# A decoder layer on eight cores: the last two key steps run block by block, each pair of blocks normed behind it, weight splits issued one round further ahead, and the rotary key turned by one product and a second fold

## The chip, the cores and the metric

One Trainium2 chip. The same program runs on 8 cores (two dies, cores 0 to 3 and 4 to 7), each with its own inputs; no core talks to another. The metric is the device time of the slowest core in microseconds (us).

## The reference, cut to what matters

One post-norm layer on 512 tokens of width 2048: multi-head latent attention, layer norm, an MLP with squared ReLU, layer norm, all in float32.

```python
h = x @ w_in                                   # 512 x (512 + 512 + 64)
cq, ckv, k_rope = h[:, :512], h[:, 512:1024], h[:, 1024:]
cq, ckv = rms_norm(cq, q_norm), rms_norm(ckv, kv_norm)
q  = (cq @ w_uq).reshape(S, 16, 128 + 64)      # 16 heads: 128 plain, 64 rotary
kv = (ckv @ w_ukv).reshape(S, 16, 128 + 128)   # 16 heads: key, value
k  = concat([k_nope, rope(k_rope)])            # one rotary key for all heads
p  = softmax(causal(q @ k.T * 192 ** -0.5))
x  = layer_norm(ALPHA * x + (p @ v) @ w_o)
out = layer_norm(ALPHA * x + square(relu(x @ w1)) @ w2)
```

## The kernel before

**Work per core.** Each core owns 64 of the 512 tokens (16 of each block of 128) and does everything for them; the latents of all 512 keys (`ckv`) and the rotary key are computed on every core. All weights pass through every core: 171 chunks of 128 x 2048 float32 (1 MB), each of two *units* of 128 x 1024.

**Splits.** Products are done in float32r. `split(u)` makes a unit's high part on ScalarE (L376, a copy) and its low part on VectorE (L682, a subtraction), and TensorE multiplies high by high, high by low and low by high. `hi_made`, `lo_made` and `used` count units in one fixed order, which `early_order()` writes out for the first 46. A unit's two parts lie in a *part buffer*: 4 shared ones, and 7 more in places that are needed later; each split first waits until the unit that had the buffer before is `used`. `take_turns` deals out the buffers: the last four units before the values, uk 4 to uk 7, get those of uk 0, uk 3, kv 14 and kv 15.

**Loads.** The block `sp` (L325, L339) issues the chunks in order. There are 9 landing buffers and spare places; a chunk's issue waits until the chunk that had the place is split (`lo_made`) or until the spare place is free (scores made, probabilities transposed, and so on). In the range of 90 to 175 us these waits are, in order: the splits of units 39, 41, 43 and 45, `used` of uk 7, the splits of 47 and 49, the scores, the transposes, attention, and then, for `w_o`'s last four chunks, the splits of units 51, 53, 55 and 57. Units 46 to 53 are those of `w_uv`.

**Stages, with the units' names.**
1. *Latents.* `keys_step(k)`, k = 0 to 15 (unit kv k, L1007 and L1014): 3 products for each of four blocks of 128 tokens into banks 0 to 3, 2 for the rotary key into bank 4. Between them `query_step` (q), then six rounds `up_query_step` (uq), `fold_queries` (L997), `keys_step`.
2. *Key block* (about 83 to 121 us). `up_key_step(p)`, p = 0 to 7 (uk p, L980 to L982), turns the plain queries into latent space; ScalarE copies the rows out (`keep_latent_rows`, L435), TensorE turns them (`turn_latents(p)`, L1067), ScalarE and VectorE keep high and low (`keep_abs(p)`, L439 and L755). In between run key steps 13, 14 and 15. After step 15: `square_keys` (L448) for the four blocks, four copies from PSUM (L776), variance, root (L480) and inverse root (L691 to L695) for all four, the norm by VectorE (L781) and ScalarE (L453), 16 transposes (L1131), `keep_keys(f)` (L458, L760) four times. The rotary key is copied (L478), folded by a product (L1122), multiplied by cosine and sine on 64 partitions each (L786, L787), added (L789), and split (L498, L799).
3. *Attention.* Four groups of queries: `score(i)` (L1075 to L1077, L1163, L1164), `find_max(i)` (L813, L816, L821), `exp_scores(i)` (L512), `norm_probs(i)` (L825, L827), `transpose_probs(i)` (L1173), `keep_probs(i)` (L522, L834), `attend(i)` (L980 to L982), `keep_latents(i)` (L530, L842).
4. *Values* (w_uv): eight products per unit pair (L980 to L982), `keep_head_rows` (L558), `turn_heads` (L1213), then `w_o` with `residual` (L1235), layer norm, up, down, layer norm.

Engines run their instructions in program order; every hand-over is a semaphore. So the order in each engine's block is written out by hand, and that is what the change edits.

Of the kernel before, what the change touches and what calls it, by code (L numbers as in the profile page):

```python
# [64 lines left out]
T_IDENT, T_FOLD, T_MASK, T_COSQ, T_SINQ = 0, 128, 256, 384, 448  # L65
T_ROPE, T_LN, T_SEL = 512, 1024, 1056
# [38 lines left out]
def mla_mlp_program(nc, w_x, w_kv, w_q, w_uq, w_uk, w_uv, w_o, w_up, w_down, table_in, ln2_rows, out):  # L105
# [4 lines left out]
    with ExitStack() as ctx:  # L110
        ARENA = 57104 * 4
# [38 lines left out]
        kr_hi, kr_lo = sb("kr_hi", [P, S], f32r), sb("kr_lo", [P, 2, S], f32r)  # L150
# [12 lines left out]
        kr_rows = at("kr_rows", area_k + 10 * KB, [P, S])  # L163
        kr_cos, kr_sin = at("kr_cos", area_k + 12 * KB, [P, S]), at("kr_sin", area_k + 14 * KB, [P, S])
# [23 lines left out]
        ident, fold = table[:, T_IDENT:T_IDENT + P], table[:, T_FOLD:T_FOLD + OWN]  # L188
        turned_fold = table[:, T_FOLD:T_FOLD + P]
# [26 lines left out]
        kv_done, kv_kept = sem("kv_done"), sem("kv_kept")  # L216
# [5 lines left out]
        kv_normed_act, kv_normed_dve, kv_hi_made, kv_lo = sem("kv_normed_act"), sem("kv_normed_dve"), sem("kv_hi_made"), sem("kv_lo")  # L222
        kv_transposed, kv_t_hi, kv_t_lo = sem("kv_transposed"), sem("kv_t_hi"), sem("kv_t_lo")
        kr_kept, kr_folded, kr_turned = sem("kr_kept"), sem("kr_folded"), sem("kr_turned")
# [90 lines left out]
        def _(sp):  # L315
# [11 lines left out]
            for half in range(2):  # L327
                for n in range(2):
# [31 lines left out]
        def _(act):  # L360
# [30 lines left out]
            act.activation(cq_stat[1], cq_stat[0], ACT.Sqrt).then_inc(root_made, 1)  # L391
            act.wait_ge(scale_made, 1)
# [28 lines left out]
            for i in range(N_UQ):  # L421
                following = ("uq", 2 * i + 2) if i < N_UQ - 1 else ("uk", 0)
                split(UNIT_OF[following], UNIT_OF[following] + 1)
# [5 lines left out]
                split(UNIT_OF["kv", 8 + i])  # L429
# [12 lines left out]
            def square_keys(t):  # L442

                act.wait_ge(kv_done, t + 1)
# [5 lines left out]
            def norm_keys(t):  # L450

                latents = ckv_n[:, t, :]
                act.activation(latents, latents, ACT.Copy, scale=kv_stat[4][:, t:t + 1]).then_inc(kv_normed_act, 1)  # L453
# [7 lines left out]
            split(UNIT_OF["uk", 2], UNIT_OF["uk", 3])  # L461
# [3 lines left out]
            split(UNIT_OF["kv", 14])  # L465
# [11 lines left out]
            act.wait_ge(used, UNIT_OF["kv", 15] + 1)  # L477
            act.activation(kr_rows[:, :], bank[:, 4, :], ACT.Copy).then_inc(kr_kept, 1)  # L478
            act.wait_ge(var_made, 2)
            act.activation(kv_stat[1], kv_stat[0], ACT.Sqrt).then_inc(root_made, 1)  # L480
            keep_abs(3)
            keep_latent_rows(4)
            act.wait_ge(scale_made, 2)
            act.wait_ge(kv_kept, TT)
            norm_keys(2)
            norm_keys(3)
            keep_latent_rows(5)
            keep_keys(0)
            keep_abs(4)
            keep_keys(1)  # L490
            keep_latent_rows(6)
            keep_keys(2)
            keep_abs(5)
            keep_keys(3)
            keep_latent_rows(7)
            act.wait_ge(kr_turned, 3)
            for half in range(2):
                act.activation(kr_hi[OWN * half:OWN * half + OWN, :], kr_cos[0:OWN, :], ACT.Copy).then_inc(kr_hi_made, 1)  # L498
# [34 lines left out]
            split(2 * C_UV, 2 * C_UV + 1)  # L533

            act.wait_ge(kr_turned, 3)
# [46 lines left out]
            def swap_stats(n):  # L582
# [3 lines left out]
                act.wait_ge(var_made, 3 + n)  # L586
# [81 lines left out]
        def _(dve):  # L668
# [29 lines left out]
            link(dve.memset(kr_lo[:, :, :].bitcast(f32), 0.0))  # L698
# [13 lines left out]
            inv_root(cq_stat, 1)  # L712

# [29 lines left out]
            for i in range(N_UQ):  # L743
                following = ("uq", 2 * i + 2) if i < N_UQ - 1 else ("uk", 0)
                split(UNIT_OF[following], UNIT_OF[following] + 1)
# [4 lines left out]
                split(UNIT_OF["kv", 8 + i])  # L750
# [11 lines left out]

            turn_rotary(1)
            split(UNIT_OF["uk", 2], UNIT_OF["uk", 3])
            keep_rotary(0)
            split(UNIT_OF["kv", 14])
# [3 lines left out]
            split(*range(UNIT_OF["kv", 15], 2 * C_UV))  # L770
            keep_abs(2)
            for t in range(TT):
                dve.wait_ge(kv_squared, t + 1)
                if t == TT - 1:
                    variance(kv_stat, kv_stat[0], 1.0 / LORA, RMS_EPS)
                dve.tensor_copy(ckv_n[:, t, :], bank[:, t, :]).then_inc(kv_kept, 1)  # L776
            inv_root(kv_stat, 2)
            dve.wait_ge(scale_made, 2)
            dve.wait_ge(kv_kept, TT)
            for t in range(2):  # L780
                dve.tensor_scalar(ckv_n[:, t, :], ckv_n[:, t, :], kv_stat[4][:, t:t + 1], None, ALU.mult).then_inc(kv_normed_dve, 1)  # L781
# [597 lines left out]
```

## Time and profile before

| what | us |
|---|---|
| median of three timed runs | 597.92 (595.39 to 609.56) |
| the profiled execution | 595.18 |
| its span on the slowest core, core 5 | 593.4 |
| spans of the eight cores | 588.7 to 593.4 |
| busy in the span: TensorE, VectorE, ScalarE | 498.6, 476.4, 424.2 |
| read from HBM, per core | 179.93 MB |

"Busy" is the time in which an engine has an instruction in it; an idle time is shown in square brackets before the instruction that ends it, with the engine that released it. PEclk is the clock granted to TensorE as a share of full speed (2.4 GHz; the lower level is 1.2 GHz). The span is what the trace covers on one core; the profiled execution's own time is 1.8 us longer.

### The profile page before, as it was taken

What the parts mean: (1) busy time and instruction counts of PE and PEld (TensorE: products, weight loads), DVE (VectorE), ACT (ScalarE), POOL (GpSimd) and SP (SyncE); (2) the same over time, 40 slices, a digit from 0 to 9 for tenths busy, and PEclk for the clock granted to TensorE, in tenths of its full rate; (3) what the DMA queues carried; (4) which work ended last, traced back from release to release, by engine and by line L of the source; (5) the groups of instructions that cost most, each with busy time, mean ns of one, the idle gap of its engine ahead of it and who ended that gap; (6) DMA issues with size and microseconds to landing.
All of it is one profiled execution on the core that took longest, in us unless ns stands there. A gap on an engine that the chain in (4) does not pass through costs nothing.

```text
span 593.4 us, 6155 instructions; the slowest of 8 cores (588.7 to 593.4 us)
## 1 busy us (share of the span) xinstructions
PE 498.6 (84%) x2176; PEld 353.4 (60%) x2176; DVE 476.4 (80%) x544; ACT 424.2 (71%) x544; POOL 1.2 (0%) x6
## 2 busy tenths in 40 slices
PE   3899997989899938888888888888999998778773
PEld 2578885779886625555565565556566565445441
DVE  2668666877579977989888898888789998778786
ACT  3558677755498867777878778777698996666672
POOL 0000000000000000000000000000000000000000
PEclk9999999899899987999999999999899999999997
DMA  8999997420969999999999999999999999999980
GB/s 226 334 347 344 342 344 265 149 100 10 336 232 311 345 345 341 348 340 320 350 342 348 339 348 321 347 342 350 335 346 331 340 346 344 335 347 332 344 288 36
DMA packets 25526, 180.85 MB, mean 305 GB/s; under 512 B 2836, under 2 KB 2836, under 8 KB 3992
## 3 DMA queue, kind: packets, MB, share of 16 engines
q1 hardware_dynamic: 25496, 180.47, 89.4%
q8 instruction: 17, 0.28, 0.2%
q14 instruction: 13, 0.11, 0.1%
HBM read 179.93 MB, written 0.52 MB: 304 GB/s over the span
## 4 chain that ended last, share of the span: by engine, by line
PE 34%; DVE 31%; DMA 19%; ACT 11%; issue 4%; SPq 1%; ACTq 0%; DVEq 0%
DVE parts L682 24%; DMA raw<-w_down 11%; PE bank L989 9%; ACT parts L376 8%; PE bank L990 7%; PE bank L1007 6%; DMA spare<-w_down 6%; DMA raw<-w_q 3%; PE bank L1262 2%; PE bank L980 2%; PE bank L982 2%; PE bank L981 2%; PE bank L997 1%; PE bank L1014 1%; DVE hid_t L943 1%
## 5 line engine op out<-in xcount | busy, mean ns | idle before, releaser
L682 DVE TENSOR_TENSOR parts<-raw,parts 128x1024 fp32r<-128x1024 f32 x206 | 241.6, 1219 | 49.7 <-ACT parts L376 49.4
L376 ACT ACTIVATE parts<-raw 128x1024 fp32r<-128x1024 f32 x206 | 207.6, 1051 | 45.8 <-DMA raw<-w_down 18.7
L682 DVE TENSOR_TENSOR parts<-spare,parts 128x1024 fp32r<-128x1024 f32 x110 | 129.4, 1218 | 16.5 <-ACT parts L376 16.4
L989 PE MATMUL bank<-parts,h_t 128*128 128x512 f32 x256 | 113.2, 442 | 28.0 <-DVE parts L682 25.1
L989 PE MATMUL bank<-parts,hid_t 128*128 128x512 f32 x256 | 114.7, 448 | 21.7 <-DVE parts L682 21.2
L376 ACT ACTIVATE parts<-spare 128x1024 fp32r<-128x1024 f32 x110 | 111.8, 1052 | 18.1 <-DMA spare<-w_down 10.5
L990 PE MATMUL bank<-parts,hid_t 128*128 128x512 f32 x256 | 102.6, 401 | 0.0
L990 PE MATMUL bank<-parts,h_t 128*128 128x512 f32 x256 | 102.0, 398 | 0.0
L989 PEld LDWEIGHTS bank<-parts,hid_t 128*128 128x128 f32 x256 | 49.0, 192 | 72.1 <-DVE parts L682 59.6
L989 PEld LDWEIGHTS bank<-parts,h_t 128*128 128x128 f32 x256 | 48.9, 191 | 71.6 <-DVE parts L682 55.5
L990 PEld LDWEIGHTS bank<-parts,h_t 128*128 128x128 f32 x256 | 49.2, 192 | 6.9
L990 PEld LDWEIGHTS bank<-parts,hid_t 128*128 128x128 f32 x256 | 49.3, 193 | 6.6
L682 DVE TENSOR_TENSOR early_parts<-raw,early_parts 128x1024 fp32r<-128x1024 f32 x24 | 28.6, 1221 | 9.7 <-ACT early_parts L376 9.7
L1007 PE MATMUL bank<-early_parts 128*128 128x512 f32 x120 | 29.9, 398 | 2.7 <-DVE early_parts L682 2.7
L376 ACT ACTIVATE early_parts<-raw 128x1024 fp32r<-128x1024 f32 x24 | 24.4, 1057 | 8.7 <-DMA raw<-w_kv 4.0
L989 PE MATMUL bank<-parts,o_t 128*128 128x512 f32 x64 | 27.1, 423 | 4.0 <-DVE parts L682 4.0
L1007 PEld LDWEIGHTS bank<-early_parts 128*128 128x128 f32 x120 | 21.9, 188 | 8.7 <-DVE early_parts L682 4.3
L1007 PE MATMUL bank<-parts 128*128 128x512 f32 x72 | 19.6, 426 | 8.3 <-DVE parts L682 8.3
L630 ACT ACTIVATE relu<-bank 128x256 f32<-128x256 f32 x16 | 6.2, 384 | 27.0 <-PE bank L1262 27.0
L990 PE MATMUL bank<-parts,o_t 128*128 128x512 f32 x64 | 25.2, 395 | 0.0
L1007 PEld LDWEIGHTS bank<-parts 128*128 128x128 f32 x72 | 14.6, 207 | 11.4 <-DVE parts L682 8.3
L624 ACT ACTIVATE up_rows<-bank 128x512 f32<-128x512 f32 x16 | 9.6, 600 | 13.9 <-PE bank L990 13.9
(174 smaller groups left out, 545.5 us busy)
## 6 DMA issues: line engine op xcount, KB each, us to landing
raw<-w_down SPq DMA_DIRECT2D x41, 1024.0 KB, 27.2
raw<-w_up SPq DMA_DIRECT2D x36, 1024.0 KB, 15.1
spare<-w_up SPq DMA_DIRECT2D x28, 1024.0 KB, 15.9
spare<-w_down SPq DMA_DIRECT2D x22, 1024.0 KB, 27.5
raw<-w_o SPq DMA_DIRECT2D x11, 1024.0 KB, 6.9
raw<-w_kv SPq DMA_DIRECT2D x7, 1024.0 KB, 21.6
raw<-w_uq SPq DMA_DIRECT2D x6, 1024.0 KB, 23.2
spare<-w_o SPq DMA_DIRECT2D x5, 1024.0 KB, 10.7
```

Of the source, the lines that this page charges most:

```text
L376: act.activation(high, landed_cols, ACT.Copy).then_inc(hi_made, 1)
L624: act.activation(up_rows[:, j % 2, :], bank[:, 4 + j % 2, :], ACT.Copy).then_inc(up_kept, 1)
L630: act.activation(relu[:, :, :], bank[:, 2 + j % 2, 0:4 * OWN].rearrange("p (k n) -> p k n", k=4), ACT.Relu).then_inc(relu_made, 1)
L682: dve.tensor_tensor(low, landed_cols, high.bitcast(f32), ALU.subtract).then_inc(lo_made, 1)
L943: dve.tensor_tensor(hid_t[:, 4 * j:4 * j + 4, 1, :], relu_sq[:, :, :], hid_t[:, 4 * j:4 * j + 4, 0, :].bitcast(f32), ALU.subtract)\
L980: pe.matmul(dst, w_hi, a_hi, start=start, stop=False, skip_group_check=shared)
L981: pe.matmul(dst, w_hi, a_lo, start=False, stop=False, skip_group_check=shared)
L982: return pe.matmul(dst, w_lo, a_hi, start=False, stop=stop, skip_group_check=shared)
L989: pe.matmul(bank[:, b, :], left(x[:, k, :, :]), hi(u)[:, cols], start=start and i == 0, stop=False, skip_group_check=True)
L990: last = pe.matmul(bank[:, b, :], left(x[:, k, :, :]), lo(u)[:, cols], start=False, stop=stop and i == 1, skip_group_check=True)
L1007: last = pe.matmul(bank[:, t, :], tokens, weights[:, S:S + LORA], start=k == 0 and m == 0, stop=k == KD - 1 and m == 2, skip_group_check=True)
L1262: last = pe.matmul(bank[:, 2 + j % 2, OWN * i:OWN * i + OWN], up_rows[:, j % 2, P * i:P * i + P], fold, start=True, stop=True)
```

## The change

- `early_order`: units kv 0, kv 1 come before x 0, and the four half loads of the first two chunks are issued chunk by chunk. The latents' blocks of steps 0 and 1 run first, then the rotary products of both.
- The table's fold matrix is 192 columns wide instead of 128 (`turned_fold`, `twin_fold`), so the table grows by 64 columns.
- In the six query rounds the splits of ScalarE and VectorE are moved up by one round (three units).
- Key step 14 and 15: both rotary products first (`kr_done`), then `last_steps(t)` for one block at a time, both steps' six products, with turns of latents and the fold of the rotary key between them. The counter `used` moves for both units at the end of the last block.
- The norm goes by pairs of blocks: two squares, variance, root, inverse root, then VectorE multiplies both blocks from PSUM into `ckv_n`. The four copies and ScalarE's norms are gone.
- The rotary key: one multiply on 128 partitions, `twin_fold` adds and doubles it by a product, ScalarE and VectorE split it from PSUM.
- The remaining turns are arranged anew: turns 4 and 5 and `up_key_step(6)` come before the 16 transposes, turn 7 between the first score products.
- The splits of units 46 and 47 come after `exp_scores(0)` on ScalarE and after `norm_probs(0)` on VectorE, not before `find_max(0)`.
- The first value product waits for each of the last four latents by itself; `residual` of the first quarter goes ahead of `turn_heads(3)`.

```diff
@@ early_order
-    order = [("kv", 0), ("x", 0), ("kv", 1), ("x", 1), ("q", 0), ("q", 1)]
+    order = [("kv", 0), ("kv", 1), ("x", 0), ("x", 1), ("q", 0), ("q", 1)]
@@ scalar
             act.activation(cq_stat[1], cq_stat[0], ACT.Sqrt).then_inc(root_made, 1)
+            split(*range(UNIT_OF["uq", 2], UNIT_OF["kv", 8] + 1))
             act.wait_ge(scale_made, 1)
...
             for i in range(N_UQ):
-                following = ("uq", 2 * i + 2) if i < N_UQ - 1 else ("uk", 0)
-                split(UNIT_OF[following], UNIT_OF[following] + 1)
+                ahead = UNIT_OF["uq", 4] + 3 * i
+                split(ahead, ahead + 1)
                 keep_query_rows(i)
...
-                split(UNIT_OF["kv", 8 + i])
+                split(ahead + 2)
...
             swap_rotary(1)
-            split(UNIT_OF["uk", 2], UNIT_OF["uk", 3])
+            split(UNIT_OF["kv", 15])
             keep_rotary(0)
             keep_latent_rows(0)
             keep_latent_rows(1)
-            split(UNIT_OF["kv", 14])
+            split(UNIT_OF["uk", 4])
             keep_abs(0)
             keep_rotary(1)
             keep_latent_rows(2)
             keep_abs(1)
             keep_latent_rows(3)
-            split(*range(UNIT_OF["kv", 15], 2 * C_UV))
+            split(UNIT_OF["uk", 5])
+
+
+            act.wait_ge(kr_done, 1)
+            act.activation(kr_rows[:, :], bank[:, 4, :], ACT.Copy).then_inc(kr_kept, 1)
+            square_keys(0)
             keep_abs(2)
-            for t in range(TT):
-                square_keys(t)
...
+            square_keys(1)
+            root_keys(0)
+            split(UNIT_OF["uk", 6])
+            square_keys(2)
             keep_abs(3)
+            square_keys(3)
+            root_keys(1)
+            split(UNIT_OF["uk", 7])
             keep_latent_rows(4)
...
+            act.wait_ge(kr_summed, 1)
+            act.activation(kr_hi[:, :], bank[:, 4, :], ACT.Copy).then_inc(kr_hi_made, 1)
             keep_latent_rows(5)
+            keep_abs(4)
             keep_keys(0)
-            keep_abs(4)
+            keep_latent_rows(6)
             keep_keys(1)
...
-            split(2 * C_UV, 2 * C_UV + 1)
...
             exp_scores(0)
+            split(2 * C_UV, 2 * C_UV + 1)
             exp_scores(1)
@@ vector
-            link(dve.memset(kr_lo[:, :, :].bitcast(f32), 0.0))
...
+            def square_roots(g):
+
+                stat = [column[:, 2 * g:2 * g + 2] for column in kv_stat]
+                dve.wait_ge(kv_squared, 2 * g + 2)
+                variance(stat, stat[0], 1.0 / LORA, RMS_EPS)
+                inv_root(stat, g + 2)
+
+            def norm_keys(g):
+
+                dve.wait_ge(scale_made, g + 2)
+                for t in range(2 * g, 2 * g + 2):
+                    dve.tensor_scalar(ckv_n[:, t, :], bank[:, t, :], kv_stat[4][:, t:t + 1], None, ALU.mult).then_inc(kv_normed, 1)
...
+            dve.wait_ge(kr_folded, 1)
+            dve.tensor_tensor(kr_turning[:, :], bank[:, 4, :], rope_k, ALU.mult).then_inc(kr_turned, 1)
+            square_roots(0)
+            norm_keys(0)
+            split(UNIT_OF["uk", 6])
             keep_abs(3)
...
+            square_roots(1)
+            norm_keys(1)
+            split(UNIT_OF["uk", 7])
...
             norm_probs(0)
+            split(2 * C_UV, 2 * C_UV + 1)
             find_max(1)
@@ tensor
-            keys_step(14)
+
+
+            def last_steps(t):
+
+                latent_block(KD - 2, t)
+                last = latent_block(KD - 1, t)
+                if t < TT - 1:
+                    last.then_inc(kv_done, 1)
+                else:
+                    last.then_inc(used, 2)
+
+            pe.wait_ge(lo_made, UNIT_OF["kv", 15] + 1)
+            rotary_key(KD - 2)
+            rotary_key(KD - 1).then_inc(kr_done, 1)
+            last_steps(0)
             turn_latents(2)
-            keys_step(15)
-            turn_latents(3)
-            up_key_step(4)
-
-
+            last_steps(1)
             pe.wait_ge(kr_kept, 1)
             pe.matmul(bank[:, 4, :], turned_fold, kr_rows[:, :], start=True, stop=True).then_inc(kr_folded, 1)
+            last_steps(2)
+            turn_latents(3)
+            last_steps(3)
+            up_key_step(4)
+            pe.wait_ge(kr_turned, 1)
+            pe.matmul(bank[:, 4, :], twin_fold, kr_turning[:, :], start=True, stop=True).then_inc(kr_summed, 1)
+            turn_latents(4)
             up_key_step(5)
...
-            pe.wait_ge(ol_lo, KL * TT)
             for i in range(2 * N_UV):
...
                 for f in range(KL):
+                    if i == 0:
+                        pe.wait_ge(ol_lo, KL * (TT - 1) + f + 1)
```

## Rows read from the trace of the kernel before

**Rows 1.** Busy us by stretch: PE, PEld, DVE, ACT, POOL; clock, DMA share, GB/s

```profile
0.00:96.00 96.00, 82.83 (x376) 66.05 (x377) 59.15 (x71) 59.76 (x80) 1.19 (x6) 1.00 0.97 323
96.00:168.00 72.00, 62.67 (x410) 56.33 (x409) 50.16 (x101) 43.83 (x92) 0.00 (x0) 0.95 0.44 149
168.00:576.00 408.00, 345.78 (x1368) 227.00 (x1368) 355.31 (x355) 315.30 (x366) 0.00 (x0) 0.97 1.00 339
```

**Rows 2.** SP's issues around 165 us: core 5, then core 1

```profile
165.66 9.60 SPq L339 DMA_DIRECT2D raw<-w_o  x4
...
161.91 9.60 SPq L339 DMA_DIRECT2D raw<-w_o  x4
```

**Rows 3.** Spans of these two cores

```profile
core 1: 588.7 us, clock 0.967
...
core 5: 593.4 us, clock 0.970
```

**Rows 4.** Timeline of TensorE, core 5: start, length, line, idle before it

```profile
103.92 0.73 PE L1067 MATMUL bank<-table,rows 128*128 128x128 f32 x4 [3.16 <-DVE q_abs_lo L755]
...
121.65 0.50 PE L1075 MATMUL bank<-ckv_t_hi,q_abs_hi 128*128 128x512 f32 x1 [1.41 <-DVE q_abs_lo L755]
...
136.09 0.85 PE L1173 MATMUL bank<-table,probs 128*128 128x128 f32 x6 [0.77 <-DVE probs_t_lo L834]
...
157.84 0.38 PE L980 MATMUL bank<-parts,o_lat 128*128 128x256 f32 x1 [2.75 <-DVE o_lat L842]
```

**Rows 5.** Busy time by shorter stretches, core 5, then core 1

```profile
104.00:108.00 4.00, 4.00 (x13) 2.96 (x13) 3.83 (x13) 3.05 (x9) 0.00 (x0) 0.57 0.87 299
121.00:136.00 15.00, 13.26 (x80) 12.06 (x80) 12.17 (x27) 8.99 (x18) 0.00 (x0) 1.00 0.19 70
158.00:162.00 4.00, 4.00 (x23) 4.00 (x24) 0.90 (x1) 1.06 (x1) 0.00 (x0) 0.62 1.00 412
...
153.00:160.00 7.00, 4.38 (x37) 4.38 (x38) 3.79 (x8) 3.75 (x9) 0.00 (x0) 1.00 0.99 307
```

**Rows 6.** Timeline of TensorE on core 1

```profile
155.62 0.39 PE L980 MATMUL bank<-parts,o_lat 128*128 128x256 f32 x1 [2.76 <-DVE o_lat L842]
```

**Rows 7.** Timeline of the opening, core 5: TensorE, ScalarE

```profile
27.66 0.50 PE L989 MATMUL bank<-early_parts,own 128*128 128x512 f32 x1 [0.96 <-DVE early_parts L682]
...
34.82 1.06 ACT L376 ACTIVATE parts<-raw 128x1024 fp32r<-128x1024 f32 x1 [2.98 <-DMA raw<-w_q]
```

**Rows 8.** Timeline of the first query round: ScalarE's copy, TensorE's fold

```profile
51.40 0.67 ACT L398 ACTIVATE rows<-bank,small 128x512 f32<-128x512 f32 x1
...
54.32 1.00 PE L997 MATMUL bank<-table,rows 128*128 128x64 f32 x8
```

**Rows 9.** Timeline of the key block: TensorE, ScalarE's splits

```profile
93.73 2.91 PE L1007 MATMUL bank<-parts 128*128 128x512 f32 x12
...
107.01 1.38 PE L1122 MATMUL bank<-kr_rows,table 128*128 128x512 f32 x2
...
94.55 3.91 ACT L376 ACTIVATE parts<-raw 128x1024 fp32r<-128x1024 f32 x4
```

**Rows 10.** Timeline of the norms and copies: ScalarE, VectorE

```profile
101.83 0.58 ACT L439 ACTIVATE q_abs_hi<-bank 128x512 fp32r<-128x512 f32 x1
102.30 0.59 ACT L448 ACTIVATE squares<-bank 128x512 f32<-128x512 f32 x1
...
103.69 1.88 DVE L776 COPY ckv_n<-bank 128x512 f32<-128x512 f32 x3
...
107.16 0.88 DVE L781 TENSOR_SCALAR ckv_n<-ckv_n,small 128x512 f32<-128x512 f32 x2
```

**Rows 11.** Timeline around the first maximum: TensorE's last product, VectorE

```profile
125.20 0.39 PE L1164 MATMUL bank<-kr_lo,qr 128*128 128x512 f32 x1
...
126.21 0.49 DVE L813 TENSOR_TENSOR bank<-bank,table 128x128 f32<-128x128 f32 x2
```

**Rows 12.** Timeline of the last latents on VectorE

```profile
154.56 3.23 DVE L842 SCALAR_TENSOR_TENSOR o_lat<-bank,table,o_lat 128x256 fp32r<-128x256 f32 x8 [0.88 <-ACT o_lat L530]
```

More of the change, by code:

```diff
@@ L149, in mla_mlp_program @@
         ckv_t = [sb(f"ckv_t_{part}", [P, KL, S], f32r) for part in ("hi", "lo")]
-        kr_hi, kr_lo = sb("kr_hi", [P, S], f32r), sb("kr_lo", [P, 2, S], f32r)
+        kr_hi, kr_lo = sb("kr_hi", [P, S], f32r), sb("kr_lo", [P, S], f32r)
+        place[0] = area_k + 38 * KB
         area_t = place[0]
@@ L325, in load_half @@
                 sp.dma_start(raw_of(n)[:, cols], source(n)[:, cols]).then_inc(signal, 16)
-            for half in range(2):
-                for n in range(2):
+            for n in range(2):
+                for half in range(2):
                     load_half(n, half, half_loaded[n][half])
@@ L712, in _ @@
             inv_root(cq_stat, 1)
+            split(*range(UNIT_OF["uq", 2], UNIT_OF["kv", 8] + 1))
             def keep_nope(i):
@@ L743, in _ @@
             for i in range(N_UQ):
-                following = ("uq", 2 * i + 2) if i < N_UQ - 1 else ("uk", 0)
-                split(UNIT_OF[following], UNIT_OF[following] + 1)
+                ahead = UNIT_OF["uq", 4] + 3 * i
+                split(ahead, ahead + 1)
                 if 1 <= i <= 4:
@@ L749, in _ @@
                     turn_rotary(0)
-                split(UNIT_OF["kv", 8 + i])
+                split(ahead + 2)
             def keep_abs(p):
@@ L1015, in keys_step @@
                                      stop=k == KD - 1 and m == 1, skip_group_check=True)
-                last.then_inc(used, 2 if k == 1 else 1)
+                return last
+            def keys_step(k):
+                pe.wait_ge(lo_made, UNIT_OF["kv", k] + 1)
+                for t in range(TT):
+                    latent_block(k, t)
+                rotary_key(k).then_inc(used, 1)
             def query_step(i):
@@ L1077, in score_latents @@
                 pe.matmul(dst, q_lo, ckv_t[0][:, f, 0:n], start=False, stop=False)
-            keys_step(0)
-            keys_step(1)
+            for k in range(2):
+                pe.wait_ge(lo_made, UNIT_OF["kv", k] + 1)
+                for t in range(TT):
+                    latent_block(k, t)
+            pe.wait_ge(lo_made, UNIT_OF["x", 0] + 1)
+            rotary_key(0).then_inc(used, 1)
+            rotary_key(1).then_inc(used, 2)
             query_step(0)
@@ L1163, in score @@
                     pe.matmul(dst, rotary, kr_hi[:, 0:n], start=False, stop=False)
-                    last = pe.matmul(dst, rotary, kr_lo[:, hh, 0:n], start=False, stop=True)
+                    last = pe.matmul(dst, rotary, kr_lo[:, 0:n], start=False, stop=True)
                 last.then_inc(scored, 1)
@@ L1228, in _ @@
                     turn_heads(i // 2 - 1)
-            turn_heads(3)
             def residual(x, q, b):
@@ L1239, in _ @@
             pe.wait_ge(alpha_lo, 1)
+            pe.wait_ge(uv_kept, 6)
+            residual(own, 0, 6)
+            turn_heads(3)
             for q in range(QUARTERS):
@@ L1242, in _ @@
                     pe.wait_ge(z_made, q - 1)
-                residual(own, q, 6 + q % 2)
+                if q:
+                    residual(own, q, 6 + q % 2)
                 for i in range(8):
```

126 lines of the change are left out of this document (47 added, 79 removed).

## The prediction

> **What bounds the kernel now.** I read the busy shares by stretch first, because an average over the whole span hides stages with different limits. The DMA engines are used at 0.97 until 96 us, at 0.44 from 96 to 168 us and at 1.00 from 168 to 576 us [rows 1]; TensorE, VectorE and ScalarE are at 0.87 or less in that last, long stretch (VectorE 355.31 of 408 us). So the kernel is one stream of weights with a hole in it. In the hole the landing buffers are full, and a load can only be issued once a unit has been split or used.
>
> The second view is SP's issues. On core 5 the last four `w_o` loads begin to be issued at 165.66 us and take 9.6 us, one about every 3.1 us; on core 1 they begin at 161.91 us [rows 2]. Core 5 lasts 593.4 us and core 1 588.7 us [rows 3]. From that issue to the end it is 427.7 and 426.8 us: the end follows the restart of the stream (I call it the restart) within a microsecond. The wait in front of it stands in `sp`: the chunk's buffer comes free with the split of unit 51. That split waits for the second value-product step on TensorE, and so for attention, and so for the key block of 90 to 121 us that the diff rewrites. **Whatever the change gives or takes before 165 us moves the end by as much; what it does later hides under the stream.**
>
> The third view is TensorE's idle time in the hole [rows 4]: 3.16 us before a turn of latents at 103.92, 1.41 us at 121.65 before the first score, 0.77 us at 136.09 before the probability transposes, 2.75 us at 157.84 before the value products. After the first and the last of them the granted clock stood at 0.57 and 0.62 for 4 us, near the lower level of 1.2 GHz; after 1.41 us it stayed at 1.00, that is 2.4 GHz [rows 5]. On core 1 an idle time of 2.76 us in the same place as the last was followed by no fall [rows 5, 6].
>
> **The change, part by part.**
>
> *Opening* (`early_order`, load order, no memset of `kr_lo`). TensorE waited 0.96 us at 27.66 for a split that stood behind the memset [rows 7]. Without it TensorE goes on some 1 us earlier, but ScalarE next sits 2.98 us for a `w_q` load and splits at 34.82 [rows 7], and what that load feeds starts no earlier. A load is late next, so most is given back: bounds 0 and 1.0 us, I take 0.1, since on this slowest core the load is the gate. The two latent steps ahead of `w_kr` fill time in which TensorE waits for the first query load anyway: 0. The 64 more table columns are 32 KB, at 323 GB/s [rows 1] 0.1 us. Together 0.
>
> *Splits a round further ahead.* With TensorE the engine that is always busy in the six query rounds, a longer lead gains nothing. The price would be in ScalarE's queue, where `keep_query_rows` now stands behind more splits of 0.98 us each (four in 3.91 [rows 9]); behind it wait TensorE's fold and, through that, `keep_nope`. In the first round the copy moves from 51.40 to about 53.4 us and ends at 54.0, just ahead of the fold at 54.32 [rows 8]; later rounds have about 4 us of slack. Cost 0; if that cover of 0.3 us is gone, up to 1 us. SP's waits on these splits end earlier, but its loads queue behind a full stream until 96 us.
>
> *The key block.* The splits already made bring turn 1 of the latents some 0.6 us forward. Then TensorE runs two rotary steps and four blocks of six products (0.23 us each, twelve in 2.91 with the last one's tail [rows 9]), with turns and the fold between them, and ends `last_steps(3)` at about 100.9 us, as late as before. Here I see a new wait. The split of uk 6 uses the part buffer of kv 14, which in the new order is signalled only at the end of `last_steps(3)`. ScalarE reaches this split at about 99 us, right after `root_keys(0)`, and is held until 100.9; queued behind it are `square_keys(2)` and (3), `keep_abs(3)`, the second root, the split of uk 7 and `keep_latent_rows(4)`, and for the last of these TensorE waits, with its turn 4. By rows: split 0.98, square 0.8 (0.59 and some 0.2 to read the sum), turn copy 0.58, square 0.8, variance and root with their hand-overs 0.5, split 0.98, rows copy 0.6 [rows 9, 10], 5.2 in all: 106.1 us. TensorE, free at 102.6 after the twin fold (two fp32 passes took 1.38 us at a low clock [rows 9], so half at full clock), stands 3.6 us. After 3.16 us the clock was low for 4 us [rows 4, 5], so `up_key_step(5)` takes 2.6 us and not 1.4. Then a rows copy 0.6, `keep_abs(4)` 0.58 and 0.68 on VectorE, and turn 5, the last ahead of the 16 transposes, goes at 111.5.
>
> What is left behind it is less than before: eight ScalarE copies in a row of 0.6 to 0.7 us (5.1), three VectorE pieces (2.1), two turns' length and hand-overs, in all 9.25 us. Score 0 starts at 120.75 against 121.65: **0.9 us earlier**. The four PSUM copies, two of three rotary multiplies and ScalarE's two norms that go were partly in this chain; their room is taken by the hold. Bounds: 4.2 us earlier, if uk 6 holds nobody and the transposes follow the last block directly; 1.0 us later, if the hand-overs cost another 2 us.
>
> The new norms read PSUM. No row shows a multiply by a column from PSUM: from SBUF it is 0.44 us (two in 0.88), a copy from PSUM is 0.63 (three in 1.88) [rows 10]. I take 0.65, after the one that reads the same memory; the second pair, in the chain, costs 0.4 us more than by the other. The Trainium skill (VectorE: DVE Perf Modes, "Why PSUM operands drop a tier") says that an fp32 operand in PSUM leaves only the base rate, where SBUF to SBUF doubles it, which speaks against norming from PSUM; the two rows agree (0.63 against 0.44), and by the SBUF rate the sum would be 0.4 us lower.
>
> *Splits of units 46 and 47 behind `norm_probs(0)`.* They take 2.36 us of VectorE. Before, they stood ahead of `find_max(0)`, which started at 126.21, 0.6 us after score 0's last product ended at 125.59 [rows 11]. Now `find_max(0)` gains these 0.6 us, but 2.4 us stand between `norm_probs(0)` and `find_max(1)`, in the chain that ends in `keep_probs(0)` and the transposes at 136.09, for which TensorE already waited 0.77 us [rows 4]. VectorE's waits for the exponentials aren't filled, as the splits stand after the first. Net **1.8 us later**. TensorE is done with score 2 about 3.0 us before that, near the 3.16 us after which the clock fell [rows 4, 5]: 4 x (1 - 0.6) = **1.6 us later**; bounds 0 and 1.7.
>
> *Value products.* The first unit now waits for the last four latents one by one. VectorE makes eight in 3.23 us [rows 12], 0.40 each, so TensorE starts 1.2 us sooner and is done with four groups 0.36 us after the last latent instead of 1.42: **1.1 us earlier**. The idle time falls from 2.75 to about 1.5 us, near the 1.41 after which no clock fell, so the fall of 158 to 162 us goes: 4 x 0.38 [rows 5] = **1.5 us earlier**; bounds 0 and 1.5. `residual` ahead of `turn_heads(3)` lies after the restart: 0.
>
> Sum at the restart: 0.9 - 1.8 - 1.6 + 1.1 + 1.5 = 0.1 us earlier. The profiled execution took 595.18 us (span 593.4 and 1.8 around it), so 595.1. The runs shown have their median at 597.92 and their lowest at 595.39; the middle of these two lies 1.5 us above the profiled one. Forecast 596.7 us.
>
> **Rivals.**
> 1. *The two stages trade* (the sum above): restart within 1.5 us of now, 596.7 us. Chance 0.50.
> 2. *The key block's gain comes whole*: uk 6's buffer holds no one up and the 3.16 us vanish. For it: nearly all splits are made ahead; against it: the place of the signal. Restart 4.2 - 1.8 - 1.6 + 1.1 + 1.5 = 3.4 us earlier, 593.3 us. Chance 0.22.
> 3. *Slower, by ScalarE held at uk 6*: the held queue is 2 us longer than reckoned, so score 0 comes 1.0 us later than now; the late start brings the clock falls at both later places: 1.0 + 1.8 + 1.7 - 1.1 = 3.4 us later, 600.1 us. For it: core 5 fell at the value products after 2.75 us; against it: core 1 did not after 2.76. It decides once the hold costs 0.9 us more than in the sum. Chance 0.22.
> 4. *The stream isn't the bound after the change*: compute falls behind by more than VectorE's 53 idle us of the last stretch can recover [rows 1], or the splits ahead hold the six rounds. Over 610 us, 0.04. A change that starts the stream 12 us earlier would need all idle time in the hole and more: under 586, 0.02.
>
> The range takes in 1 to 3 and 1.3 us, half the distance of the two lower runs, on each side: 592 to 602 us (what is left out: rival 4 and the edges of 2 and 3). A measurement tells about 2%, 12 us, from no change: faster 0.02, same 0.94, slower 0.04.
>
> **What would show it.** Idle time of 3 to 4 us before turn 4 with a low clock behind it, and ScalarE held some 2 us before the split of uk 6; score 0 near 120.8 us; the six probability transposes near 137 us with 3 us idle before them; the value products after about 1.5 us of idle at full clock; the restart near 165.5 us, and about 427.5 us from there to the end on every core. No hold at uk 6 makes rival 2 true. A restart that moves by several us with an end that stays would break the whole argument.

## The result, and the profile after

| | before | after |
|---|---|---|
| median, us | 597.18 (595.12 to 609.56, 21 runs) | 598.55 (596.40 to 609.26, 21 runs) |
| ratio after / before, 95% interval | | 1.0026 (1.0014 to 1.0039) |

The changed kernel is 0.3% slower, 1.6 us: small, but clear of the noise. The forecast was 596.7 us, 0.5 us below what the kernel before took here: the measured time lies in the forecast range, but it moved the other way.

The profiled executions hold the answer once they are laid side by side. Spans of the changed kernel:

```profile
core 1: 603.1 us, clock 0.858
...
core 4: 592.1 us, clock 0.965
core 5: 594.8 us, clock 0.960
core 6: 597.7 us, clock 0.964
core 7: 598.0 us, clock 0.968
```

In some executions of either kernel, as in this one, the cores of one die run at a lower clock than the others, so the ratios leave out executions that this made clearly longer, and every section below is read from the other, undisturbed cores (here 4 to 7; the rows are core 5's). Busy time by stretch, the columns of [rows 1]:

```profile
0.00:96.00 96.00, 85.25 (x389) 67.82 (x389) 62.05 (x73) 63.27 (x86) 1.19 (x6) 1.00 0.98 321
96.00:168.00 72.00, 63.41 (x395) 57.50 (x394) 44.52 (x97) 37.74 (x82) 0.00 (x0) 0.91 0.43 151
168.00:576.00 408.00, 346.54 (x1370) 229.23 (x1370) 354.54 (x354) 314.32 (x367) 0.00 (x0) 0.97 1.00 338
```

The picture of [rows 1] stands: a full stream, a hole, a full stream. What differs is the clock in the hole, 0.91 against 0.95. SP's issue of the last `w_o` chunks, which answers to [rows 2]:

```profile
166.35 9.60 SPq L340 DMA_DIRECT2D raw<-w_o  x4
```

The restart comes 0.7 us later on this core. Next, TensorE's idle times in the hole, to be held against [rows 4], with two of the products that ran behind the 3.03 us:

```profile
104.53 1.12 PE L1080 MATMUL bank<-table,rows 128*128 128x128 f32 x4 [2.56 <-ACT rows L437]
...
109.90 0.63 PE L1080 MATMUL bank<-table,rows 128*128 128x128 f32 x4 [0.59 <-DVE q_abs_lo L758]
...
114.29 0.63 PE L1080 MATMUL bank<-table,rows 128*128 128x128 f32 x4 [0.61 <-DVE q_abs_lo L758]
...
134.59 1.39 PE L1205 MATMUL bank<-table,probs 128*128 128x128 f32 x6 [3.03 <-DVE probs_t_lo L840]
135.63 0.46 PE L1088 MATMUL bank<-ckv_t_hi,q_abs_hi 128*128 128x128 f32 x1
135.89 0.42 PE L1089 MATMUL bank<-ckv_t_lo,q_abs_hi 128*128 128x128 f32 x1
...
160.04 0.36 PE L987 MATMUL bank<-parts,o_lat 128*128 128x256 f32 x1 [1.67 <-DVE o_lat L848]
```

And the granted clock (third number from the right) by shorter stretches of the same core:

```profile
104.00:108.00 4.00, 3.47 (x12) 2.96 (x13) 3.18 (x5) 1.02 (x3) 0.00 (x0) 0.57 0.00 0
...
132.00:136.00 4.00, 1.41 (x8) 1.44 (x9) 3.44 (x10) 1.36 (x5) 0.00 (x0) 0.84 0.37 154
136.00:140.00 4.00, 4.00 (x21) 4.00 (x20) 1.71 (x5) 1.66 (x6) 0.00 (x0) 0.50 0.02 6
140.00:144.00 4.00, 4.00 (x20) 4.00 (x20) 1.17 (x6) 0.85 (x5) 0.00 (x0) 0.50 0.00 0
144.00:148.00 4.00, 4.00 (x32) 4.00 (x32) 3.00 (x5) 1.84 (x2) 0.00 (x0) 0.88 0.00 0
...
160.00:164.00 4.00, 3.96 (x33) 4.00 (x34) 2.13 (x4) 1.82 (x3) 0.00 (x0) 1.00 1.01 420
```

The reader sees every idle time that was forecast, the first of them a microsecond shorter: 2.56 us before turn 4 (forecast 3.6), 3.03 us before the six probability transposes (3.0), 1.67 us before the value products (1.5), the last with no fall behind it. What was not forecast is how long the middle one is paid for. After 3.03 us without work TensorE stood at 0.50, the lower level of 1.2 GHz, through 136 to 144 us, and its 128-column products took 0.41 us each. By the clock column of the rows from 132 to 148 us it was low for (0.16 + 0.50 + 0.50 + 0.12) x 4 / 0.5 = 10.2 us. On core 4 of the same execution, after the same idle time, it was low for (0.22 + 0.50 + 0.13) x 4 / 0.5 = 6.8 us:

```profile
132.00:136.00 4.00, 3.31 (x23) 3.34 (x23) 2.81 (x10) 1.78 (x6) 0.00 (x0) 0.78 0.02 4
136.00:140.00 4.00, 4.00 (x20) 4.00 (x20) 1.93 (x7) 0.03 (x1) 0.00 (x0) 0.50 0.01 2
140.00:144.00 4.00, 4.00 (x32) 4.00 (x31) 2.88 (x5) 2.67 (x6) 0.00 (x0) 0.87 0.00 0
```

VectorE's queue shows why TensorE waited. The two splits stand between `norm_probs(0)` and `find_max(1)`, though score 1 was complete (its last product, L1196, started at 126.94 and took 0.34 us):

```profile
126.18 0.88 DVE L833 TENSOR_SCALAR probs<-probs,small 128x512 f32<-128x512 f32 x2
126.98 2.35 DVE L685 TENSOR_TENSOR parts<-raw,parts 128x1024 fp32r<-128x1024 f32 x2
129.25 0.49 DVE L819 TENSOR_TENSOR bank<-bank,table 128x128 f32<-128x128 f32 x2
```

One account for the whole hole, as means over all eight cores of the kernel before and over ten undisturbed cores in two executions of the kernel after (each the difference of two starts in TensorE's timeline; the restart is the end of unit 51's low part):

| section | before | after | change | forecast |
|---|---|---|---|---|
| start to first `up_key_step` product | 81.56 | 80.64 | -0.9 | 0 |
| to the second half of score 0 | 38.58 | 36.74 | -1.8 | -0.9 |
| to the six probability transposes | 14.44 | 16.13 | +1.7 | +1.8 |
| to the last `attend` product | 18.73 | 22.78 | +4.1 | +1.6 |
| to the restart | 10.42 | 8.24 | -2.2 | -2.6 |
| restart | 163.7 | 164.5 | +0.8 | -0.1 |

The row that ends at the last `attend` product is odd in a telling way: before, all eight cores took 18.7 us; after, each of the ten took 21.9 (the four whose clock was low for 6.8 us) or 23.0 to 23.5 (the six with 10.2 us). The diff leaves TensorE's work in that section as it was, so the low clock is the suspect; the run with the wait filled, below, tests it.

### The profile page after: what moved, and what is told of

Read it like the earlier page. It is cut to its first block, busy times and chain, and to the rows that moved or that the text cites. A ratio compares the mean times of both kernels' runs of the same rounds, so it can differ in the third digit from the quotient of the medians.

```text
span 603.1 us, 6153 instructions; the slowest of 8 cores (592.1 to 603.1 us)
## 1 busy us (share of the span) xinstructions
PE 528.9 (88%) x2178; PEld 391.7 (65%) x2178; DVE 473.4 (79%) x544; ACT 424.7 (70%) x542; POOL 1.2 (0%) x6
## 4 chain that ended last, share of the span: by engine, by line
PE 43%; DVE 30%; DMA 14%; ACT 9%; issue 4%; SPq 0%; ACTq 0%; DVEq 0%
DVE parts L685 24%; PE bank L996 11%; PE bank L997 9%; PE bank L1012 7%; ACT parts L377 7%; DMA raw<-w_down 6%; DMA spare<-w_down 5%; PE bank L1298 3%; DMA raw<-w_kv 3%; PE bank L987 2%; PE bank L989 2%; PE bank L988 2%; PE bank L1020 1%; PE bank L1004 1%; DVE hid_t L950 1%
## 5 line engine op out<-in xcount | busy, mean ns | idle before, releaser
L996 PE MATMUL bank<-parts,h_t 128*128 128x512 f32 x256 | 120.6, 471 | 22.6 <-DVE parts L685 18.3
L996 PE MATMUL bank<-parts,hid_t 128*128 128x512 f32 x256 | 114.8, 448 | 16.1 <-DVE parts L685 15.8
L997 PE MATMUL bank<-parts,h_t 128*128 128x512 f32 x256 | 110.8, 433 | 0.0
L996 PEld LDWEIGHTS bank<-parts,h_t 128*128 128x128 f32 x256 | 54.9, 214 | 63.0 <-DVE parts L685 48.3
L997 PEld LDWEIGHTS bank<-parts,h_t 128*128 128x128 f32 x256 | 56.1, 219 | 7.0
L685 DVE TENSOR_TENSOR early_parts<-raw,early_parts 128x1024 fp32r<-128x1024 f32 x24 | 28.4, 1222 | 8.6 <-ACT early_parts L377 8.6
L1012 PE MATMUL bank<-early_parts 128*128 128x512 f32 x120 | 33.7, 437 | 1.2 <-DVE early_parts L685 1.2
L996 PE MATMUL bank<-parts,o_t 128*128 128x512 f32 x64 | 28.6, 447 | 2.6 <-DVE parts L685 2.6
L1012 PEld LDWEIGHTS bank<-early_parts 128*128 128x128 f32 x120 | 25.7, 218 | 6.5 <-DVE early_parts L685 1.6
L1012 PE MATMUL bank<-parts 128*128 128x512 f32 x72 | 22.9, 473 | 7.9 <-DVE parts L685 7.9
L997 PE MATMUL bank<-parts,o_t 128*128 128x512 f32 x64 | 27.7, 433 | 0.0
L1012 PEld LDWEIGHTS bank<-parts 128*128 128x128 f32 x72 | 16.4, 235 | 11.6 <-DVE parts L685 7.9
## 6 DMA issues: line engine op xcount, KB each, us to landing
spare<-w_o SPq DMA_DIRECT2D x5, 1024.0 KB, 10.4
```

The source lines that it names most:

```text
L685: dve.tensor_tensor(low, landed_cols, high.bitcast(f32), ALU.subtract).then_inc(lo_made, 1)
L996: pe.matmul(bank[:, b, :], left(x[:, k, :, :]), hi(u)[:, cols], start=start and i == 0, stop=False, skip_group_check=True)
L997: last = pe.matmul(bank[:, b, :], left(x[:, k, :, :]), lo(u)[:, cols], start=False, stop=stop and i == 1, skip_group_check=True)
L1012: last = pe.matmul(bank[:, t, :], tokens, weights[:, S:S + LORA], start=k == 0 and m == 0, stop=k == KD - 1 and m == 2, skip_group_check=True)
```

## The experiments

Theory A: what the change gains elsewhere is given back by the place of the splits of units 46 and 47, partly as a wait, mostly as a low clock behind it. Rival B: they cost next to nothing and the loss comes from ScalarE held at uk 6. Rival C: the stream after the restart got slower and the hole is not what matters. The runs were made on three chips; every ratio is against the kernel before on the same chip. Each section is a mean in us over the undisturbed cores of one profiled execution.

| kernel | ratio to before (95%) | first uk product to score | score to transposes | transposes to last `attend` | restart |
|---|---|---|---|---|---|
| before | 1 | 38.6 | 14.4 | 18.7 | 163.7 |
| after, again | 1.0031 (1.0004, 1.0059) | 36.5 | 16.1 | 22.6 | 164.0 |
| splits back | 0.9909 (0.9884, 0.9934) | 36.5 | 14.4 | 18.7 | 158.9 |
| wait filled | 0.9953 (0.9936, 0.9971) | 36.5 | 16.1 | 18.7 | 160.6 |
| before, splits moved | 1.0087 (1.0064, 1.0109) | 38.3 | 16.1 | 22.9 | 169.8 |
| no hold | 0.9978 (0.9954, 1.0002) | 34.2 | 16.1 | 22.8 | 162.3 |
| splits back, no hold | 0.9863 (0.9833, 0.9893) | 34.1 | 14.4 | 18.7 | 156.6 |
| work before the restart | 1.0066 (1.0031, 1.0102) | 36.3 | 16.1 | 22.8 | 168.6 |
| work behind the restart | 1.0016 (0.9996, 1.0036) | 36.3 | 16.1 | 22.3 | 164.0 |
| all latents awaited (third chip) | 1.0057 (1.0033, 1.0081) | 36.4 | 16.1 | 23.1 | 167.9 |
| memset back (third chip) | 1.0005 (0.9983, 1.0027) | 36.5 | 16.1 | 22.1 | 164.7 |
| splits in VectorE's waits, no hold (third chip) | 0.9874 (0.9839, 0.9909) | 34.1 | 14.2 | 18.7 | 157.1 |

**The changed kernel again**, unedited, as the base of its group.

> The changed kernel once more, unedited, so that the edits beside it are compared on one chip. Ratio to before 1.001 to 1.004 by the 21 runs seen. A second profile also tells whether the time from the restart of the weight stream (issue of w_o's last four loads) to the end is about 427 us again, as before, or 428 to 432 us as in the first profile of the change.

The ratio is 1.0031 (1.0004 to 1.0059) and confirms the first.

**The splits back.** The kernel after, with the splits of 46 and 47 where they had been:

```diff
@@ scalar
+            split(2 * C_UV, 2 * C_UV + 1)
             act.wait_ge(kr_turned, 1)
...
             exp_scores(0)
-            split(2 * C_UV, 2 * C_UV + 1)
@@ vector
+            split(2 * C_UV, 2 * C_UV + 1)
             find_max(0)
...
             norm_probs(0)
-            split(2 * C_UV, 2 * C_UV + 1)
```

> The changed kernel with the splits of units 46 and 47 put back ahead of find_max(0) and of the first exponentials. Theory A (they make TensorE wait 3.0 us ahead of the six transposes, and the clock then falls for up to 9 us): that wait goes back below 1 us, no fall, the restart comes about 1.8 + 4.7 = 6 us earlier than in the changed kernel, ratio to before near 0.994. Theory B (the loss lies in the key block's new order or in its hold at uk 6): the wait goes but the time gains under 1 us, ratio 1.002.

591.38 us, 0.9909, better than the 0.994 expected. From 1.0028 (the middle of the two results of the kernel after) that is 0.0119, about 7 us, for the two splits moved in both queues; the restart came 5 to 6 us earlier. TensorE's rows, core 5:

```profile
130.39 0.85 PE L1205 MATMUL bank<-table,probs 128*128 128x128 f32 x6 [0.76 <-DVE probs_t_lo L840]
```

```profile
132.00:136.00 4.00, 4.00 (x37) 4.00 (x36) 2.78 (x10) 1.81 (x9) 0.00 (x0) 1.00 0.02 6
136.00:140.00 4.00, 4.00 (x36) 4.00 (x35) 3.01 (x5) 2.34 (x6) 0.00 (x0) 1.00 0.00 0
```

The wait of [rows 4] is back at 0.76 us, no fall follows, and 36 products fit in 4 us where 20 did. Theory A holds for the wait and the fall together; the rest of the change is a gain of 0.9%.

**The wait filled.** The wait and the low clock come together, so this run takes only the clock away: twelve products, whose result nobody reads, while TensorE waits.

```diff
             score(2)
+            for _ in range(12):
+                pe.matmul(bank[:, 3, :], qr[:, 0, 0:8, :].rearrange("p h n -> p (h n)"), kr_hi[:, :], start=True, stop=True, skip_group_check=True)
             transpose_probs(1)
```

> The changed kernel with 12 products of 512 columns, whose results nobody reads, put into TensorE's 3.0 us wait ahead of the second probability transposes. Nothing else moves. If the fall of the clock behind that wait is what costs, the granted clock stays at 1.00 there and the restart comes 3.2 to 4.8 us earlier, ratio to before near 0.996. If the wait itself is the cost and the fall only goes with it, nothing changes: 1.0026.

```profile
129.53 2.91 PE L1229 MATMUL bank<-kr_hi,qr 128*128 128x512 f32 x12
132.72 0.85 PE L1205 MATMUL bank<-table,probs 128*128 128x128 f32 x6 [0.28 <-DVE probs_t_lo L840]
```

```profile
132.00:136.00 4.00, 3.72 (x32) 3.33 (x32) 2.81 (x10) 1.78 (x6) 0.00 (x0) 1.00 0.02 4
136.00:140.00 4.00, 4.00 (x35) 4.00 (x35) 2.76 (x11) 2.03 (x6) 0.00 (x0) 1.00 0.01 2
```

595.39 us, 0.9953. The transposes come as late as before this edit (16.1 us behind the score), yet the section behind them takes 18.7 us on all undisturbed cores. So the low clock alone is worth 1.0028 - 0.9953 = 0.0075, 4.5 us, where the account has 4.1 us; what is left to the run with the splits back, 0.0044 or 2.6 us, is the wait (1.7 us in the account). These two differences are uncertain by some 2 us each.

**The kernel before with only the splits moved.**

```diff
@@ scalar
-            split(2 * C_UV, 2 * C_UV + 1)
-
             act.wait_ge(kr_turned, 3)
...
             exp_scores(0)
+            split(2 * C_UV, 2 * C_UV + 1)
@@ vector
-            split(2 * C_UV, 2 * C_UV + 1)
...
             norm_probs(0)
+            split(2 * C_UV, 2 * C_UV + 1)
```

> The kernel before with only the splits of units 46 and 47 moved behind the first exponentials and norm_probs(0). Theory A: TensorE waits about 3.0 us ahead of the second transposes, clock falls, restart 1.8 + 1.5 to 4.8 us later, ratio to before 1.006 to 1.011. Theory B: under 2 us later, ratio below 1.003.

602.52 us, 1.0087: 5.2 us slower with nothing else changed. On core 5 the six transposes wait 3.02 us; over six cores the section before them is on average 1.7 us longer than before and the one behind them 4.2 us. The part costs about as much alone (+0.9%) as within the change (+1.2%).

**No hold.** The splits of uk 6 and uk 7 behind the work that was queued behind them:

```diff
@@ scalar
             root_keys(0)
-            split(UNIT_OF["uk", 6])
...
             root_keys(1)
-            split(UNIT_OF["uk", 7])
             keep_latent_rows(4)
+            split(UNIT_OF["uk", 6])
+            split(UNIT_OF["uk", 7])
@@ vector
             norm_keys(0)
-            split(UNIT_OF["uk", 6])
...
             norm_keys(1)
+            split(UNIT_OF["uk", 6])
             split(UNIT_OF["uk", 7])
```

> The changed kernel with the splits of uk 6 and uk 7 moved behind keep_latent_rows(4) on ScalarE and behind norm_keys(1) on VectorE, so that nothing is queued behind the wait for kv 14's part buffer. If the hold at uk 6 makes TensorE's 2.56 us of idle before turn 4, that wait shrinks below 1 us and its clock fall goes; score 0 starts 2 to 3 us earlier, the splits behind norm_probs(0) still cost the same; ratio to before 0.998 (against 1.0026). If the wait before turn 4 comes from the norms or the turns themselves, it only moves on: 1.0026.

First ScalarE in the kernel after, held at the split until the last block is done, then TensorE without the hold:

```profile
97.33 0.20 ACT L458 ACTIVATE small<-small 128x2 f32<-128x2 f32 x1 [0.97 <-DVE small L688]
99.82 1.06 ACT L377 ACTIVATE parts<-raw 128x1024 fp32r<-128x1024 f32 x1 [2.28 <-PE bank L1012]
```

```profile
103.56 0.47 PE L987 MATMUL bank<-parts,qn 128*128 128x512 f32 x1 [0.73 <-DVE parts L685]
105.89 0.63 PE L1080 MATMUL bank<-table,rows 128*128 128x128 f32 x4 [0.71 <-DVE q_abs_lo L758]
```

596.17 us, 0.9978 (0.9954 to 1.0002), some 3 us better than the kernel after. TensorE waits 0.71 us before turn 4 in place of 2.56, and the way to the score is 2.4 us shorter. So rival B has a true mechanism of less than half the size: the hold costs about 3 us against 7 for the two splits, but with it gone the kernel only draws level, and the fall behind the 3 us wait is still there (22.8 us in the table).

**Both edits.**

> Both edits together: splits of 46 and 47 ahead of find_max(0), splits of uk 6 and uk 7 behind keep_latent_rows(4). If the two are independent and the stream's restart sets the end, ratio to before 0.991 - 0.004 = 0.987. If the gain of the key block is taken up by the next wait, 0.991 as with the first alone.

589.32 us (six runs), 0.9863 (0.9833 to 0.9893): 1.4% faster than before, 1.6% faster than after. The gains add: 0.0119 and 0.0050 make 0.0169, measured 0.0165. Against the run with no hold, on the same chip, the place of units 46 and 47 is again worth 7 us (0.9978 - 0.9863 = 0.0115). This version is faster than both kernels.

**Work before and after the restart.** The low part of one unit is computed four times over (same result), 3.6 us more of VectorE: of unit 51, whose split opens the restart, and of a unit of `w_o` just behind it.

```diff
                     landed_cols, high, low = columns_of(u)
+                    if u == 2 * C_UV + 5:      # the second kernel: 2 * C_WO + 4
+                        for _ in range(3):
+                            link(dve.tensor_tensor(low, landed_cols, high.bitcast(f32), ALU.subtract))
```

> The changed kernel with the low part of unit 51 computed four times instead of once on VectorE, 3.6 us more just ahead of the restart of the weight stream. If the end follows the restart, the time grows by 3 to 3.6 us over the changed kernel: ratio to before 1.008. If another engine sets the end, less.

> The changed kernel with the low part of unit 58 computed four times, the same 3.6 us of VectorE work, some 9 us behind the restart, where VectorE is busy all the time for the next 40 us. If the end follows the restart, nothing: ratio to before 1.0026. If VectorE's work of that stage sets the end, 1.0086.

Before the restart: 602.04 us, 1.0066 (1.0031 to 1.0102), 0.38% or 2.3 us more than the kernel after. After it: 598.45 us, 1.0016 (0.9996 to 1.0036), no loss. Both ran on one chip, so they compare directly: 0.50%, 3 us, with 2 us of uncertainty, for the same 3.6 us of work. SP's issue moved with the work in the first and not in the second (core 5; 166.35 in the kernel after):

```profile
169.14 9.83 SPq L340 DMA_DIRECT2D raw<-w_o  x4
```

```profile
165.65 9.59 SPq L340 DMA_DIRECT2D raw<-w_o  x4
```

So the end follows the restart. The two intervals overlap a little; the stronger proof is that the restart puts the nine kernels of the table that were not on the third chip in the order of their times, with one tie: it moves by 13.2 us, from 156.6 to 169.8, and the ratio from 0.9863 to 1.0087, by 13.4 us. For rival C a remainder is left open. From the restart to the end it took 427.2 us on average before, 430.3 and 428.4 in the two executions of the kernel after, but also 430.2 and 429.5 in two faster kernels (wait filled; splits back, no hold). So a stream that is slower by a microsecond after the change is neither shown nor excluded; the 7 us are not there.

**All latents awaited** by the first value product, as before the change:

```diff
+            pe.wait_ge(ol_lo, KL * TT)
             for i in range(2 * N_UV):
...
-                    if i == 0:
-                        pe.wait_ge(ol_lo, KL * (TT - 1) + f + 1)
```

> The changed kernel with the first value product waiting for all sixteen low latents again, as before. By the prediction TensorE's wait grows from 1.67 to 2.8 us (1.1 us) and on some cores the clock falls behind it (0 to 1.5 us): restart 1.1 to 2.6 us later, ratio to before 1.0045 to 1.007. If this wait doesn't matter, 1.0026.

```profile
159.49 0.45 PE L987 MATMUL bank<-parts,o_lat 128*128 128x256 f32 x1 [2.75 <-DVE o_lat L848]
```

```profile
160.00:164.00 4.00, 4.00 (x24) 4.00 (x24) 0.51 (x1) 1.06 (x1) 0.00 (x0) 0.62 0.79 250
```

608.33 us on a chip where the kernel before took 605.05: 1.0057, so the waits one by one are worth 1.0057 - 1.0028 = 0.3%, 1.7 us, hardly more than the two intervals allow. The sections say 2.1 us: from the last `attend` product to the restart it took 10.4 us here and 8.2 us in the kernel after. The 2.75 us and the clock of 0.62 of [rows 4, 5] are back to the digit.

**The memset back** (a clear of 128 x 1024 between the splits of units 7 and 8, the only thing of the old opening that was put back):

```diff
             split(*range(8))
+            link(dve.memset(kr_pair[:, :], 0.0))
             split(*range(8, UNIT_OF["kv", 7]))
```

> The changed kernel with a memset of 128 x 1024 put back on VectorE between units 7 and 8, as before. By the prediction 0.1 us, since a load is late next: the first up_key product at about 81 us as without it, ratio 1.0026. If the opening's gain of some 0.7 us in the profiles is the memset's, that product comes 0.7 to 1.0 us later, ratio 1.004.

605.39 us, 1.0005 (0.9983 to 1.0027): no loss to be seen. Its key block began at 81.8 us, like those of the two other kernels with the new opening on this chip (81.8 both). So nothing of what the opening gained is seen to come from the memset, though with eight cores that scatter by 3 us an effect of 0.5 us could hide; which part brings the gain stays open.

**The splits in VectorE's waits for the exponentials**, on the base with no hold: 46 ahead of `norm_probs(0)`, 47 ahead of `norm_probs(1)`; ScalarE's as before the change. The cut shows VectorE's lines against the kernel after:

```diff
@@ vector
+            split(2 * C_UV)
             norm_probs(0)
-            split(2 * C_UV, 2 * C_UV + 1)
             find_max(1)
+            split(2 * C_UV + 1)
             norm_probs(1)
```

> The kernel of both edits (e8_back_no_hold, ratio 0.986) with VectorE's two splits of units 46 and 47 put into its two waits for the exponentials, one after find_max(0) and one after find_max(1). The waits are 1.3 us and a split is 1.2: TensorE's waits ahead of the first two transposes, 0.4 and 0.8 us, go, restart 0.6 to 1.1 us earlier, ratio 0.985. If ScalarE's exponentials are the chain, nothing.

598.61 us against 605.05, 0.9874 (0.9839 to 0.9909), the same within the interval as 0.9863 with both splits ahead of `find_max(0)`. The expectation missed: of the 0.6 to 1.1 us only 0.2 came, since TensorE's wait ahead of the second transposes did not go but grew, from 0.76 to 1.11 us on core 5.

## Why the prediction was right and wrong

**What bounds the kernel: right.** The restart decides and what lies behind it is hidden (the work behind the restart costs nothing; 0.9863 at a restart 7 us earlier). From the restart to the end it took 425.2 to 434.6 us on undisturbed cores of single executions off the third chip, so one trace's end tells less than its restart; the forecast's "427.5 on every core" was too tight.

**Opening: 0 forecast, 0.5 to 0.9 us gained,** inside the bound of 1.0. The account has 0.9; the six other kernels with the new opening on the first two chips of the experiments began the key block at 81.0 to 81.3 us, against 81.6 in both kernels with the old one, which makes it nearer 0.5. The reason given was the load of `w_q` on the slowest core. That core's first `up_key_step` product starts 1.7 us earlier, at 81.37 instead of 83.08, but single cores scatter by more than that (79 to 83 us over the kernels run), so whether the load was the gate is not shown.

**Splits a round ahead: right,** no loss: the same section holds the six rounds as well.

**Key block: the mechanism right, the gain too small.** The hold at uk 6 was there: ScalarE idle 2.28 us, then split, squares, root, split and rows copy, and turn 4 at 23.2 us behind the first `up_key_step` product, where the forecast had 23.0 (106.1 - 83.1; its idle time of 3.6 us should have been 3.5 by its own terms). The clock behind it read 0.57. But score 0's second half came 1.8 us earlier, not 0.9. On core 5 turn 5 still came as forecast, at 28.5 us (forecast 28.4); what was left behind it took 8.6 us, not 9.25. The rest is that not every core fell behind the idle time before turn 4: the two of the ten that did not came to the score in 35.8 us, the other eight in 36.5 to 37.3. The norms from PSUM took 1.41 us for two, 0.70 each, against 0.65 taken and 0.44 from SBUF [rows 10]:

```profile
98.56 1.41 DVE L777 TENSOR_SCALAR ckv_n<-bank,small 128x512 f32<-128x512 f32 x2
```

The Trainium skill (VectorE: DVE Perf Modes, "Why PSUM operands drop a tier") says that an fp32 operand in PSUM leaves only the base rate; the trace agrees.

**Splits behind `norm_probs(0)`, the wait: right.** 1.7 us against 1.8, TensorE idle 3.03 us against 3.0.

**The clock behind that wait: the step that failed.** The forecast saw the fall coming and mis-sized it. It was priced as 4 x (1 - 0.6) = 1.6 us, with 1.7 as its upper bound, because after 3.16 us of idle time in the key block and 2.75 us at the value products the clock had been low in one stretch of 4 us only [rows 5]; the 0.57 there is (1 - 0.57) x 4 / 0.5 = 3.4 us at the lower level. Here the clock was low for 6.8 us on some cores and 10.2 on others, two and three times as long. It cost 3.2 us on the former and 4.3 to 4.8 on the latter, 4.1 on average. The rows of [rows 5] show where other falls ended, but they are no upper bound, and I used them as one. The kernel before could have told: the forecast's rows are of cores 5 and 1, and on core 6, after the same 3.16 us in the key block, the clock was low for (0.50 + 0.36) x 4 / 0.5, nearly 7 us:

```profile
101.14 1.08 PE L1067 MATMUL bank<-table,rows 128*128 128x128 f32 x4 [3.16 <-DVE q_abs_lo L755]
```

```profile
100.00:104.00 4.00, 2.86 (x9) 2.50 (x10) 3.90 (x11) 3.33 (x11) 0.00 (x0) 0.50 0.62 174
104.00:108.00 4.00, 4.00 (x11) 2.40 (x11) 3.19 (x8) 1.82 (x3) 0.00 (x0) 0.64 0.44 168
```

From its first `up_key_step` product to the score that core took 39.7 us, the others with a fall 38.4 to 38.6, and core 4, which had none, 37.6.

With 4.1 for 1.6 the sum is 2.4 us later instead of 0.1 earlier, and with 0.9 us off for the opening, 0.9 off for the key block, 0.1 off for the wait and 0.4 on for the value products it is 0.9, which is the account's 0.8 but for rounding. The timed runs say 1.6; the other 0.8 us are not accounted for. The direction hung on that one bound. That the total still lay near the forecast is partly luck: the opening and the key block gained 1.8 us more than forecast and hid most of the error. Rival 3 came out nearest in time (600.1), but by another mechanism: its hold did not lengthen the way to the score, and at the value products there was no fall.

**Value products: right,** 2.2 us against 2.6: idle 1.67 instead of 1.5 us, clock 1.00; in the run with all latents awaited both the idle time and the low clock return.

## What to carry to other kernels

Work that has slack is not free at every place of a queue. Ask which engine waits for what stands behind it. Here 2.4 us of splits stood between two steps of VectorE that TensorE's transposes wait for, though their own results were needed much later. When a moved piece makes TensorE idle for some 3 us, price what the clock does behind the wait apart from the wait itself. That price was the larger part here (4.5 of 7 us). The low stretch lasted up to three times as long as on the core that the forecast was read from, so look at every core and give the term a wide range. Filler products in the gap are a test of it: they kept the clock up and left the transposes where they were. A split that waits for a part buffer holds all that stands behind it in its queue: moved behind the urgent copies it was worth 0.5%.

## What the runs showed of the hardware

- Idle times of nearly equal length were followed by low clocks of different length in different places: after 2.56 us in the key block one stretch of 4 us at 0.57 (kernel after) and none at all with the splits back (core 5, 1.00 from 104 to 108 us); after 3.16 us in the key block (kernel before) none on core 4, 3.4 us on core 5 and nearly 7 us on core 6; after 3.03 us before the transposes 6.8 or 10.2 us.
- After the same 3.03 us one core in eight (in the run with work after the restart) and two in eight (memset back) had no fall; their section took 18.7 us. The row of core 3 of the first of these runs, next to the fallen cores' 0.50:

```profile
136.00:140.00 4.00, 4.00 (x36) 4.00 (x35) 2.76 (x11) 2.12 (x6) 0.00 (x0) 1.00 0.01 2
```

- The times of that section come in steps (18.7, 21.9, 23.0 to 23.5) and not spread out. In the kernel after they go with the length of the low stretch (6.8 us with 21.9, 10.2 us with 23.0 to 23.5). Why one core falls for longer than another after the same idle time is left open.
- The third chip took 605.05 us for the kernel before, against 597 to 598 on the others. From the restart to the end its cores took 432.6 to 440.9 us, against 425.2 to 434.6 elsewhere, so the difference lies in the long stretch where the stream of weights is full. Absolute times of different chips can't be compared.
